# Norm of the input and projection to x, B, C, dt as one stage by halves of the tokens

## The chip, the cores and the metric

One Trainium2 chip, all 8 cores, each with its own sequence and its own 16 decode samples; the cores exchange nothing. The time is the device time of the slowest core in microseconds (us). Five engines run side by side on a core, each with its own in-order instruction stream: TensorE (PE; its weight loads are PEld), VectorE (DVE), ScalarE (ACT), GpSimd (POOL) and SyncE (SP, which issues DMAs here). They are ordered by semaphores alone.

## The reference, cut

```python
u = rms_norm(x, norm_mix_w)                      # 2048 tokens + 16 samples per core, 1024 features
proj = u @ w_in
z, xbc, dt_raw, g_b, g_c, h = split(proj)        # xbc: 1536 features, dt_raw: 16
xbc, new_ssd_conv = causal_dwconv(xbc, st, ssd_conv_w, ssd_conv_b)   # 4 taps + bias
xs, bs, cs = split(silu(xbc))                    # 1024, 256, 256
dt = softplus(dt_raw + ssd_dt_bias)
# then: SSD scan over chunks of 128, gate by z, short conv, w_out, residual, ConvFFN, final norm
```

## The kernel before, in words

Everything is written by hand: each engine has one program function, and a semaphore wait stands ahead of each instruction that needs one. Stages are parted by `gate` (L372), at which all five engines wait for each other. The matmuls are bf16, the rest mostly float32. Features lie on the 128 partitions and tokens along the free side, after the input has been transposed once.

The change touches the first three stages. Stage 1 (gate 1): for 17 tiles of 128 tokens, SP loads `p1x` (three buffers), ACT squares with a row sum into `p1s`, POOL makes 1/rms by two small instructions (L655, L659), DVE scales (`p1n`), PE transposes 8 blocks into `p1T` and DVE copies them into `xnT`, the normed input by features. Stage 2 (gate 2): `wdt` is loaded, PE projects dt for all tokens, ACT makes softplus of it by Abs, Exp and Ln over 16x2064, DVE ends it, PE transposes it back to tokens and ACT and DVE store `dt_tok` and `da_tok`.

Stage 3 (gate 3): twelve feature tiles m (8 of x, 2 of B, 2 of C). For each, PE projects four blocks of 512 columns and the 16 samples out of six PSUM banks `p2b`; ACT copies them to `p2raw` (two buffers, 3 + 2048 columns); ACT makes tap 0 with the bias into `p2acc` (two buffers); DVE adds taps 1 to 3 as three 128x2048 instructions; ACT applies Silu; PE transposes 16 blocks of x and B back to tokens in `p2T`, and DVE copies them to `x_tok` or `B_tok`. Each engine's order is a loop over `it`: ACT does copy(it), tap 0(it-1), Silu(it-2); DVE does to_tokens(it-3), taps(it-1); PE does project(it), transposes(it-3). Weight tiles `wra` come through four buffers, issued by POOL, and the weights `wz` of the next stage with them. Behind gate 3 the mixer stage begins with the matmuls into `SG`.

Of the kernel before, what the change touches and what calls it, by code (L numbers as in the profile page):

```python
# [12 lines left out]
T = 2048  # L13
# [87 lines left out]
class Sbuf:  # L101
# [3 lines left out]
    def __init__(self, nc):  # L105
# [10 lines left out]
        def ring(name, n, shape, dt):  # L116
            return [put(name + "abcdefgh"[j], shape, dt) for j in range(n)]
# [165 lines left out]
class Psum:  # L283


    def __init__(self, nc):
# [4 lines left out]
        self.p1T = phase(("p1Ta", 512), ("p1Tb", 512))  # L291
        *self.p2b, self.p2T = phase(*[("p2b" + "abcdef"[j], 512) for j in range(6)], ("p2T", 1024))
# [9 lines left out]
class Sems:  # L302
# [3 lines left out]
    def __init__(self, nc):  # L306
# [9 lines left out]
        self.l_const, self.v_const, self.a_ca = sem("l_const"), sem("v_const"), sem("a_ca")  # L316
# [50 lines left out]
        self.p_p6b, self.v_p6y, self.a_p6sq, self.l_p6r, self.v_p6o = sem("p_p6b"), sem("v_p6y"), sem("a_p6sq"), sem("l_p6r"), sem("v_p6o")  # L367
# [122 lines left out]
def sync_program(e, d, b, s):  # L490

    for o, i in ((b.c_nssd, d.nssd_f), (b.c_d, d.d_h), (b.c_alog, d.alog_bc), (b.c_dtb, d.dtb), (b.c_cwx, d.cw_xbc),
                 (b.c_cbx, d.cb_xbc), (b.c_cws, d.cw_sc), (b.c_cwf, d.cw_ffn), (b.c_cbf, d.cb_ffn)):
        e.dma_start(out=o[:], in_=i).then_inc(s.d_const, 16)
    for o, i in ((b.raws_x, d.st_xbc_f), (b.raws_s, d.st_sc_f)):
        e.dma_start(out=o[:], in_=i).then_inc(s.d_raws, 16)
# [3 lines left out]
    e.dma_start(out=b.c_nmix[:], in_=d.nmix_bc).then_inc(s.d_norm, 16)  # L500

    for i in range(NT):
        if i >= 3:
            e.wait_ge(s.v_p1n, i - 2)
        e.dma_start(out=b.p1x[i % 3][0:rows(i), :], in_=d.x_rows(i)).then_inc(s.d_x[i % 3], 16)
    gate(e, s, 1)


    gate(e, s, 2)
    for m in range(12):  # L510
        e.wait_ge(s.a_p2b, p2_place_st(m) + 1)
# [27 lines left out]
    gate(e, s, 4)  # L539
# [62 lines left out]
    gate(e, s, 5)  # L602
# [13 lines left out]
    gate(e, s, 6)  # L616
# [18 lines left out]
def pool_program(e, d, b, s):  # L635
# [26 lines left out]
    for i in range(NT):  # L662
# [87 lines left out]
    gate(e, s, 4)  # L750
# [28 lines left out]
    gate(e, s, 5)  # L779
# [15 lines left out]
    gate(e, s, 6)  # L795
# [4 lines left out]
    for i in range(NT):  # L800
        e.wait_ge(s.a_p6sq, i + 1)
        if i >= 2:
            e.wait_ge(s.v_p6o, i - 1)
        rstd(rows(i), b.p6s[i % 2], b.p6r[i % 2], s.l_p6r, 1024)
        e.wait_ge(s.l_p6r, 2 * i + 1)
        power(rows(i), b.p6r[i % 2], s.l_p6r)


def tensor_program(e, b, ps, s):
# [8 lines left out]
    e.wait_ge(s.v_const, 1)  # L818
    for i in range(NT):
        n = rows(i)  # L820
        e.wait_ge(s.v_p1n, i + 1)
        if i >= 2:
            e.wait_ge(s.v_xnT, i - 1)
        pv = ps.p1T[i % 2][:].bitcast(BF16)
        for k in range(8):
            last = e.transpose(pv[:, k * 128:k * 128 + n], b.p1n[i % 3][0:n, k * 128:(k + 1) * 128], b.ident_b[0:n, 0:n])
        last.then_inc(s.p_p1T, 1)
    gate(e, s, 1)


    e.wait_ge(s.v_xnT, NT)
    e.wait_ge(s.d_wdt, 16)
    for nb in range(5):
        project(b.wdt, b.xnT, ps.p2b[nb], nb, 16, s.p_p2b)
    e.wait_ge(s.v_dt, 1)
    for c in range(NCH):
        last = e.transpose(ps.p2b[5][:, c * 16:(c + 1) * 16], b.dtT[0:16, c * 128:(c + 1) * 128], b.ident_f[0:16, 0:16])
    last.then_inc(s.p_p2b, 1)
    gate(e, s, 2)

    def p2_bank(place):

        e.wait_ge(s.a_p2b, place - 5)
        return ps.p2b[place % 6]

    def xbc(m):
        wait_tile(e, s, m)
        for nb in range(5):
            project(b.wra[m % 4], b.xnT, p2_bank(p2_place(m, nb)), nb, 128, s.p_p2b)
# [16 lines left out]
    for it in range(15):
        if it < 12:
            xbc(it)
        if 0 <= it - 3 < 10:
            xbc_to_tokens(it - 3)  # L870
        if 0 <= it - 1 < 12:
            xbc_state(it - 1)
# [174 lines left out]
    gate(e, s, 4)  # L1047
# [65 lines left out]
    gate(e, s, 5)  # L1113
# [830 lines left out]
```

## Time and profile before

| | us |
|---|---|
| runs of the kernel before | 1399.28, 1401.49, 1428.62; median 1401.49 |
| the profiled execution | 1393.35, span of its slowest core 1392.2 |
| input norm, up to gate 1 | 64.6 |
| dt, up to gate 2 | 24.5 |
| x, B, C, up to gate 3 | 167.7 |
| mixer, up to its gate | 398.5 |

The three stages that change are 256.8 us, 18% of the span. The granted clock of TensorE has a mean of 0.92 on both dies. In rows of the trace the first number is the start in us from the span's start, the second the time busy; `[3.35 <-ACT ...]` is the idle time ahead of the row and what ended it.

### The profile page before, as it was taken

Reading aid. Unit: us, or ns where it says so; the run is one execution under the profiler, and the core shown is the slowest. Engines: PE = TensorE matmul, PEld = TensorE weight load, DVE = VectorE, ACT = ScalarE, POOL = GpSimd, SP = SyncE. Lnnn points to the kernel's source line nnn. Section 1 sums busy time; section 2 is a strip of 40 time slices with the busy share of each in tenths; the row PEclk is TensorE's granted clock in tenths of the full one; section 3 lists DMA queues with packets and bytes.
Section 4 is the critical chain, followed back from the end, with each engine's and each line's share of the span. In section 5 each row is a group of like instructions: output and inputs, shape, how many; then the busy total and the mean of one; then the engine's idle time right before and its main releaser. Section 6 shows DMA issues by size and latency. Waiting matters only on the chain.

```text
span 1392.2 us, 17679 instructions; the slowest of 8 cores (1382.3 to 1392.2 us)
## 1 busy us (share of the span) xinstructions
PE 1067.3 (77%) x5937; PEld 502.7 (36%) x5937; DVE 726.6 (52%) x702; ACT 533.0 (38%) x757; POOL 268.1 (19%) x308
## 2 busy tenths in 40 slices
PE   1358774488797988871799969989999893099996
PEld 1223332243343434330344434444444441044442
DVE  3604777487877878740599614454444543022222
ACT  2335554366566565623123325434444341000111
POOL 2201000134434443400366210000000000000000
PEclk9979998699999999995899989999999997599998
DMA  6415100230120112065699432222222212822232
GB/s 166 127 31 91 24 8 1 41 16 9 24 16 9 23 24 17 8 73 149 200 324 318 143 63 31 39 31 36 34 34 36 31 24 50 152 77 105 98 114 80
DMA packets 37896, 100.06 MB, mean 72 GB/s; under 512 B 7712, under 2 KB 9728, under 8 KB 36880
## 3 DMA queue, kind: packets, MB, share of 16 engines
q0 software_dynamic: 13392, 30.97, 15.6%
q1 hardware_dynamic: 24416, 67.95, 15.5%
q8 instruction: 51, 0.84, 0.3%
q14 instruction: 37, 0.30, 0.1%
HBM read 103.39 MB, written 26.92 MB: 94 GB/s over the span
## 4 chain that ended last, share of the span: by engine, by line
PE 52%; DVE 14%; DMA 11%; ACT 9%; issue 8%; POOL 2%; SPq 2%; ACTq 1%; DVEq 0%; POOLq 0%
DVE p2acca L1503 3%; DVE p2accb L1503 3%; PE p5ua L814 3%; PE p5ub L814 3%; PE p5uc L814 3%; PE p5gb L814 3%; PE p5gd L814 3%; PE p5ga L814 3%; PE p5ud L814 3%; DMA wd<-w_down_t 3%; PE p5gc L814 3%; PE p6ba L1175 3%; PE Ra L814 2%; PE p6bd L1175 2%; PE p6bc L1175 2%
## 5 line engine op out<-in xcount | busy, mean ns | idle before, releaser
L1503 DVE SCALAR_TENSOR_TENSOR p5acca<-p5rawa,c_cwf,p5acca 128x2048 f32<-128x2048 f32 x22 | 51.7, 2351 | 113.0 <-ACT p5acca L1182 111.5
L1503 DVE SCALAR_TENSOR_TENSOR p5accb<-p5rawb,c_cwf,p5accb 128x2048 f32<-128x2048 f32 x22 | 51.7, 2351 | 83.1 <-ACT p5accb L1182 82.0
L1175 PE MATMUL p6ba<-wd,hff 128*128 128x512 bf16 (+1 forms) x198 | 45.7, 388 | 48.7 <-DMA wd<-w_down_t 48.7
L1503 DVE SCALAR_TENSOR_TENSOR p2acca<-p2rawa,c_cwx,p2acca 128x2048 f32<-128x2048 f32 x18 | 42.3, 2351 | 42.3 <-ACT p2acca L1182 41.0
L1182 ACT ACTIVATE p6ja<-p6ya 128x1024 bf16<-128x1024 f32 (+1 forms) x9 | 9.5, 1057 | 125.4 <-DVE p6ya L1500 125.4
L1182 ACT ACT_TABLE_LOAD x36 | 46.2, 1283 | 19.6 <-DMA c_cbf<-cb_ffn 7.7
L1503 DVE SCALAR_TENSOR_TENSOR p2accb<-p2rawb,c_cwx,p2accb 128x2048 f32<-128x2048 f32 x18 | 42.3, 2350 | 18.5 <-ACT p2accb L1182 17.3
L708 POOL TENSOR_TENSOR xdd<-x_tok,dec_all 128x1024 bf16<-128x1024 bf16 x16 | 34.9, 2183 | 67.7 <-DVE x_tok L1497 67.7
L1503 DVE SCALAR_TENSOR_TENSOR acca<-u,c_cws,acca 128x512 f32<-128x512 f32 x32 | 46.1, 1439 | 2.9 <-ACT acca L1182 1.0
L695 POOL TENSOR_TENSOR tD<-x_tok,c_d 128x1024 bf16<-128x1024 bf16 x16 | 30.4, 1900 | 85.6 <-PE Y L985 83.2
L1175 PEld LDWEIGHTS p6ba<-wd,hff 128*128 128x128 bf16 (+1 forms) x198 | 19.4, 99 | 73.6 <-issue 51.3
L1503 DVE SCALAR_TENSOR_TENSOR accb<-u,c_cws,accb 128x512 f32<-128x512 f32 x32 | 43.7, 1366 | 2.7 <-ACT accb L1182 1.0
L1175 PE MATMUL p6bb<-wd,hff 128*128 128x512 bf16 (+1 forms) x198 | 44.2, 379 | 0.0
L1175 PE MATMUL p6bd<-wd,hff 128*128 128x512 bf16 x176 | 39.3, 379 | 0.0
L1175 PE MATMUL p6bc<-wd,hff 128*128 128x512 bf16 x176 | 39.3, 379 | 0.0
L1500 DVE TENSOR_TENSOR p6ya<-p6ba,p6xa 128x512 f32<-128x512 f32 x3 | 2.1, 691 | 65.6 <-PE p6ba L1175 55.9
L1182 ACT ACTIVATE p6jb<-p6yb 128x1024 bf16<-128x1024 f32 x8 | 8.5, 1057 | 70.6 <-DVE p6yb L1500 70.6
L762 POOL TENSOR_TENSOR oba<-dtx_q,B_q 128x1024 f32<-128x1024 f32 x8 | 17.6, 2198 | 83.2 <-DMA C_q<-scr_C 76.7
L1055 PE MATMUL p4sa<-ident_f,xs_T 128*16 128x128 f32 x8 | 2.0, 406 | 36.7 <-SPq L372 36.7
L1182 ACT ACTIVATE yn<-t 128x512 bf16<-128x512 f32 x32 | 19.9, 622 | 23.9 <-DVE t L1497 23.9
L702 POOL TENSOR_TENSOR hT<-hT,dec_all 128x1024 f32<-128x1024 f32 x15 | 28.7, 1912 | 0.1
L814 PE MATMUL p5ga<-xn2T,wrca 128*128 128x512 bf16 (+1 forms) x96 | 22.8, 382 | 6.5 <-DMA wrca<-w_ffn_t 6.5
(613 smaller groups left out, 2596.3 us busy)
## 6 DMA issues: line engine op xcount, KB each, us to landing
wd<-w_down_t POOLq DMA_DIRECT2D x5, 1024.0 KB, 24.3
ssm_s<-oba SPq DMA_DIRECT2D x8, 512.0 KB, 5.8
ssm_s<-obb SPq DMA_DIRECT2D x8, 512.0 KB, 5.5
y_p<-p6oa SPq DMA_DIRECT2D x8, 512.0 KB, 2.9
y_p<-p6ob SPq DMA_DIRECT2D x8, 512.0 KB, 2.9
p1xa<-xp SPq DMA_DIRECT2D x6, 512.0 KB, 4.4
p4xa<-xp SPq DMA_DIRECT2D x6, 512.0 KB, 6.5
x_d<-p4ya SPq DMA_DIRECT2D x6, 512.0 KB, 3.4
```

Source lines behind the costliest of these rows:

```text
L695: e.tensor_tensor(out=heads(b.tD[:]), in0=heads(b.x_tok[:, c, :]), in1=b.c_d[:].unsqueeze(2).to_broadcast([128, 16, 64]), op=ALU.mult).the ...
L702: e.tensor_tensor(out=heads(b.hT[:]), in0=heads(b.hT[:]), in1=per_head(c, 1), op=ALU.mult).then_inc(s.l_hT, 1)
L708: e.tensor_tensor(out=heads(b.xdd[:]), in0=heads(b.x_tok[:, c, :]), in1=per_head(c, 0), op=ALU.mult).then_inc(s.l_xdd, 1)
L762: e.tensor_tensor(out=b.ob[i % 2][:].rearrange("p (r n) -> p r n", r=8), in0=bc3(b.dtx_q[:, i * 8:i * 8 + 8], 8, 128), in1=b.B_q[:].unsque ...
L814: last = e.matmul(out[0:cols, 0:n], lhsT=w[:, k, 0:cols], rhs=src[:, k, c0:c0 + n], start=(k == 0), stop=(k == 7))
L1055: last = e.transpose(ps.p4s[q % 2][0:NS, j * 128:j * 128 + cols], src, b.ident_f[0:cols, 0:cols])
L1175: last = e.matmul(bank[0:n, :], lhsT=b.hff[:, k, c0:c0 + n], rhs=b.wd[:, k, hf * 512:(hf + 1) * 512], start=(k == 0), stop=(k == NFT - 1))
L1182: e.activation(out=out, in_=in_, func=func, **kw).then_inc(sem, 1)
L1500: e.tensor_tensor(out=out, in0=in0, in1=in1, op=ALU.add).then_inc(sem, 1)
L1503: e.scalar_tensor_tensor(out=out, in0=in0, scalar=scalar, in1=in1, op0=ALU.mult, op1=op1).then_inc(sem, 1)
```

## The change

Gates 1 and 2 are gone: stages 1 to 3 are one stage. Its work on x, B and C is in 24 units of 128 features by 1024 tokens: units 0 to 11 take tokens 0 to 1023, units 12 to 23 the rest. Each unit has one pair of PSUM banks (`PJ`, three pairs), one `raw` and one `xacc` buffer (three each). All 12 weight tiles stay in SBUF. Ahead of unit 0 stand the norm and transposes of token tiles 0 to 7; tiles 8 to 16 are done one per turn beside units 0 to 9. The projection of dt stands between units 11 and 12, its softplus behind unit 23. Samples are projected once, behind unit 23. The three columns that a unit of the second half needs from the first are kept by two small POOL copies (`tail`, `head`). Copies of the transposed x and B to tokens go from DVE to ACT, now 20 of 1024 columns. `p1x` has four buffers; SP loads x tile 0 and the norm's weights first and the small constants behind x tile 7. The last rows before the convolution go out by 12 DMAs of single elements without a transpose. The later stages keep their instructions (a few semaphores are shared, and gates are numbered anew).

The order of the engines in the new loop over k, cut from the diff:

```diff
@@ tensor_program
+    for i in range(8):
+        normed_to_features1(i)
+    for k in range(27):
+        if k >= 3:
+            unit_to_tokens(k - 3)
+        if 1 <= k < 10:
+            normed_to_features1(7 + k)
+        if k == 12:
+            for q in range(3):
+                project_dt(q)
+        if k < 24:
+            project_unit(k)
+        if k == 23:
+            project_samples()
...
+    def unit_to_tokens(k):
...
+        e.wait_ge(s.a_sil, k + 1)
+        for c in range(8):
+            last = e.transpose(pv[:, c * 128:(c + 1) * 128], src[:, c * 128:(c + 1) * 128], b.ident_b[:])
@@ scalar_program
+    for i in range(8):
+        square1(i)
+    for k in range(27):
...
+        if k == 12:
+            for q in range(3):
+                dt_rows(q)
+        if k < 24:
+            raw_unit(k)
+        if k >= 3:
+            unit_tokens(k - 3)
+        if k < 9:
+            square1(8 + k)
+        if k < 24:
+            first_tap_unit(k)
+        if 2 <= k < 26:
+            silu_unit(k - 2)
...
+    def raw_unit(k):
+        e.wait_ge(s.p_raw, k + 1)
...
+    act(b.sp_a[:], b.dtT[:], AF.Abs, s.a_sp)
@@ vector_program
+    for k in range(25):
+        if k < 9:
+            norm1(8 + k)
+        if 1 <= k < 10:
+            normed_to_features1(7 + k)
+        if k >= 1:
+            taps_unit(k - 1)
```

TensorE in the kernel before, in the middle of the third stage. `p2b` are the banks of the projection, `wraa` to `wrad` the weight tiles, `p2T` the transposes of the tile three earlier:

```order
L814 MATMUL p2bd<-xnT,wraa 128x16 x7
L863 MATMUL p2T<-ident_b,p2accb 128x128 [waits a_p2sil,v_p2T]
L863 MATMUL p2T<-ident_b,p2accb 128x128 x15
L854 MATMUL p2be<-ident_f,p2rawb 3x128 [waits a_p2b]
L814 MATMUL p2bf<-xnT,wrab 128x512 [waits d_w1,a_p2b]
L814 MATMUL p2bf<-xnT,wrab 128x512 x7
L814 MATMUL p2ba<-xnT,wrab 128x512 [waits a_p2b]
L814 MATMUL p2ba<-xnT,wrab 128x512 x7
```

TensorE of the change, units 15 to 17. `xacca` and `xaccb` hold the Silu results of units 12 and 13:

```order
L914 MATMUL FTb<-ident_b,xacca 128x128 [waits a_xtok,a_sil]
L914 MATMUL FTb<-ident_b,xacca 128x128 x7
L902 MATMUL PJa<-xnT,wrad 128x512 [waits a_raw,v_xnT]
L902 MATMUL PJa<-xnT,wrad 128x512 x7
L902 MATMUL PJa<-xnT,wrad 128x512 [waits v_xnT]
L902 MATMUL PJa<-xnT,wrad 128x512 x7
L914 MATMUL FTa<-ident_b,xaccb 128x128 [waits a_xtok,a_sil]
L914 MATMUL FTa<-ident_b,xaccb 128x128 x7
L902 MATMUL PJb<-xnT,wrae 128x512 [waits a_raw,v_xnT]
```

Before, the transposes stood behind the projection of their turn; now the transposes of unit k-3 stand ahead of the projection of unit k, with the wait for their Silu.

ScalarE before, at the same place: four copies of 512 columns into `p2raw`, then tap 0 of the tile before, then the Silu two tiles back:

```order
L1182 ACTIVATE p2rawb<-p2bf 128x512 [waits v_p2acc,p_p2b]
L1182 ACTIVATE p2rawb<-p2ba 128x512 [waits p_p2b]
L1182 ACTIVATE p2rawb<-p2bb 128x512 [waits p_p2b]
L1182 ACTIVATE p2rawb<-p2bc 128x512 [waits p_p2b]
L1182 ACTIVATE raws_x<-p2bd 128x16 [waits p_p2b]
L1182 ACTIVATE p2acca<-p2rawa,c_cbx,c_cwx 128x2048 [waits a_p2b,a_p2sil,p_p2T]
```

ScalarE of the change, units 15 and 16, the turn of unit 15 beginning at `rawa`; `xaccb<-xaccb` is the Silu of unit 13:

```order
L1267 ACTIVATE rawa<-PJa 128x1024 [waits p_raw,v_xtap,l_tail]
L1267 ACTIVATE x_tok<-FTb 128x8x128 [waits p_xT]
L1267 ACTIVATE xacca<-rawa,c_cbx,c_cwx 128x1024 [waits a_raw,l_head,a_sil,p_xT]
L1267 ACTIVATE xaccb<-xaccb 128x1024 [waits v_xtap]
L1267 ACTIVATE rawb<-PJb 128x1024 [waits p_raw,v_xtap,l_tail]
L1267 ACTIVATE x_tok<-FTa 128x8x128 [waits p_xT]
```

One copy of 1024 columns stands where four of 512 did, tap 0 is now of the same unit as the copy, and the copy to tokens (DVE before) stands between the two.

## Rows read from the trace of the kernel before

**Rows 1.** By stage: length, busy PE, PEld, DVE, ACT, POOL; PEclk, DMA share, GB/s
```profile
0.00:64.60 64.60, 16.54 (x136) 12.68 (x136) 32.17 (x38) 20.93 (x36) 16.85 (x46) 1.00 0.57 157
64.60:89.10 24.50, 10.91 (x56) 5.31 (x56) 2.88 (x3) 9.02 (x9) 0.74 (x1) 0.85 0.01 1
89.10:256.80 167.70, 108.51 (x664) 53.97 (x664) 98.64 (x54) 76.87 (x101) 8.59 (x18) 0.86 0.19 33
```

**Rows 2.** The timeline within one turn of the third stage
```profile
172.02 7.26 DVE L1503 SCALAR_TENSOR_TENSOR p2accb<-p2rawb,c_cwx,p2accb 128x2048 f32<-128x2048 f32 x3 [3.23 <-ACT p2accb L1182]
180.17 3.20 PE L814 MATMUL p2bf<-xnT,wraa 128*128 128x512 bf16 x8 [3.35 <-ACT p2rawb L1182]
183.64 7.26 DVE L1503 SCALAR_TENSOR_TENSOR p2acca<-p2rawa,c_cwx,p2acca 128x2048 f32<-128x2048 f32 x3 [3.23 <-ACT p2acca L1182]
```

**Rows 3.** The timeline of TensorE: bursts behind a wait, mixer stage, then third stage
```profile
317.23 1.01 PE L999 MATMUL Rd<-ident_b,yn 128*128 128x128 bf16 x8 [4.86 <-ACT yn L1182]
322.73 0.28 PE L936 MATMUL Rc<-CT,BT 128*128 128x128 bf16 x2
...
562.13 1.01 PE L999 MATMUL Ra<-ident_b,yn 128*128 128x128 bf16 x8 [4.86 <-ACT yn L1182]
568.05 0.27 PE L936 MATMUL Rd<-CT,BT 128*128 128x128 bf16 x2
...
168.55 1.89 PE L814 MATMUL p2bf<-xnT,wrad 128*128 128x512 bf16 x8 [3.35 <-ACT p2rawa L1182]
172.00 1.89 PE L814 MATMUL p2bb<-xnT,wrad 128*128 128x512 bf16 x8
...
185.31 1.89 PE L814 MATMUL p2bb<-xnT,wraa 128*128 128x512 bf16 x8
```

**Rows 4.** Busy time by stretch, as in rows 1: 180 to 183 us
```profile
180.00:183.00 3.00, 2.83 (x8) 1.14 (x9) 0.42 (x1) 3.00 (x6) 0.00 (x0) 0.60 0.00 0
```

**Rows 5.** Groups by line and shape: count, busy us, mean ns, idle before
```profile
L1182 ACT ACTIVATE p2acca<-p2rawa,c_cbx,c_cwx 128x2048 f32<-128x2048 f32 x6 | 12.7, 2119 | 0.0
L1182 ACT ACTIVATE p2acca<-p2acca 128x2048 bf16<-128x2048 f32 x4 | 7.6, 1899 | 0.0
L1182 ACT ACTIVATE p1na<-p1xa 128x1024 bf16<-128x1024 f32 x6 | 6.3, 1057 | 18.8 <-DMA p1xa<-xp 15.8 <-POOL p1ra L659 1.7 <-POOL p1rb L659 1.3
L1182 ACT ACTIVATE x_tok<-Ra 128x1024 bf16<-128x1024 bf16 x6 | 6.0, 1008 | 0.0
L1182 ACT ACTIVATE acca<-u,c_cws 128x512 f32<-128x512 f32 x16 | 11.6, 723 | 26.3 <-DVE u L1497 22.5 <-issue 3.5
L1182 ACT ACT_TABLE_LOAD x36 | 46.2, 1283 | 19.6 <-DMA c_cbf<-cb_ffn 7.7 <-PE SG L887 5.1 <-PE Rb L957 3.8
```

**Rows 6.** The timeline of one tile of the input norm
```profile
25.49 1.06 ACT L1182 ACTIVATE p1na<-p1xa 128x1024 bf16<-128x1024 f32 x1 [3.28 <-DMA p1xa<-xp]
27.85 1.28 DVE L1503 SCALAR_TENSOR_TENSOR p1na<-p1xa,p1rb,c_nmix 128x1024 bf16<-128x1024 f32 x1 [1.38 <-POOL p1rb L659]
29.39 1.01 PE L826 MATMUL p1Tb<-ident_b,p1na 128*128 128x128 bf16 x8 [2.25 <-DVE p1na L1503]
```

**Rows 7.** The DMA table of 255 to 275 us: KB, median us to landing
```profile
wrba<-w_in_t POOLq DMA_DIRECT2D x1, 256.0 KB, 5.0
wrbe<-w_in_t POOLq DMA_DIRECT2D x1, 256.0 KB, 9.9
```

**Rows 8.** The timeline of dt's softplus and of the third stage's end
```profile
79.59 3.94 ACT L1182 ACTIVATE sp_a<-sp_a 16x2064 f32<-16x2064 f32 x2
83.64 2.30 DVE L1530 SCALAR_TENSOR_TENSOR dtT<-dtT,sp_a 16x2064 f32<-16x2064 f32 x1 [19.06 <-ACT sp_a L1182]
86.08 1.86 PE L837 MATMUL p2bf<-ident_f,dtT 16*128 16x16 f32 x16 [9.34 <-DVE dtT L1530]
...
254.19 0.59 ACT L1182 ACTIVATE p2sx<-p2bc 16x512 f32<-16x512 f32 x1 [1.73 <-DMA xbc_s<-p2sx]
256.86 1.19 PE L885 MATMUL SG<-da_tok,lst_f 128*128 128x256 f32 x2 [20.77 <-SPq L372]
```

More of the change, by code:

```diff
@@ L824, in tensor_program, with project_unit @@
-        pv = ps.p1T[i % 2][:].bitcast(BF16)
         for k in range(8):
             last = e.transpose(pv[:, k * 128:k * 128 + n], b.p1n[i % 3][0:n, k * 128:(k + 1) * 128], b.ident_b[0:n, 0:n])
[L827 to L834, printed above, removed]
+        last.then_inc(s.p_nT, 1)
+    def project_unit(k):
+        half, m = divmod(k, 12)
+        out = pair("unit", k)
+        if k < 12:
+            e.wait_ge(s.d_w[m % 4], 16 * (m // 4 + 1))
+        for nb in range(2):
+            e.wait_ge(s.v_xnT, half * 8 + 4 * nb + 4)
+            c0 = half * 1024 + nb * 512
+            for kk in range(8):
+                last = e.matmul(out[:, nb * 512:(nb + 1) * 512], lhsT=b.wra[m][:, kk, :], rhs=b.xnT[:, kk, c0:c0 + 512],
+                                start=(kk == 0), stop=(kk == 7))
+        last.then_inc(s.p_raw, 1)
@@ new lines, in unit_to_tokens, with project_dt @@
+    def unit_to_tokens(k):
+        half, m = divmod(k, 12)
+        if m >= 10:
+            return
+        pv = turn("x", k)[:].bitcast(BF16)
+        src = b.xacc[k % 3][:].bitcast(BF16)[:, 0:1024] if m < 8 else b.BT[:, m - 8, half * 1024:(half + 1) * 1024]
+        e.wait_ge(s.a_sil, k + 1)
+        for c in range(8):
+            last = e.transpose(pv[:, c * 128:(c + 1) * 128], src[:, c * 128:(c + 1) * 128], b.ident_b[:])
+        last.then_inc(s.p_xT, 1)
+    def project_dt(q):
+        out = pair("dt", q)
+        if q == 0:
+            e.wait_ge(s.d_wdt, 16)
+        if q == 2:
+            e.wait_ge(s.v_xnT, NT)
+        for nb in range(2 if q < 2 else 1):
+            c0, n = (q * 1024 + nb * 512, 512) if q < 2 else (T, NS)
+            for kk in range(8):
+                last = e.matmul(out[0:16, nb * 512:nb * 512 + n], lhsT=b.wdt[:, kk, :], rhs=b.xnT[:, kk, c0:c0 + n],
+                                start=(kk == 0), stop=(kk == 7))
+        last.then_inc(s.p_dt, 1)
@@ new lines, in project_samples @@
+    def project_samples():
+        out = pair("samples", 0)
+        for m in range(12):
+            for kk in range(8):
+                last = e.matmul(out[:, m * NS:(m + 1) * NS], lhsT=b.wra[m][:, kk, :], rhs=b.xnT[:, kk, T:TT],
+                                start=(kk == 0), stop=(kk == 7))
+        last.then_inc(s.p_xsm, 1)
+    e.wait_ge(s.v_const, 1)
+    for i in range(8):
[12 more added lines that the diff above has]
+            project_samples()
@@ L835, in tensor_program @@
+    bank = turn("dt", 0)
     e.wait_ge(s.v_dt, 1)
     for c in range(NCH):
[L837 to L849, printed above, removed]
@@ L866, in tensor_program @@
[L866 to L872, printed above, removed]
+        last = e.transpose(bank[:, c * 16:(c + 1) * 16], b.dtT[0:16, c * 128:(c + 1) * 128], b.ident_f[0:16, 0:16])
+    last.then_inc(s.p_dt, 1)
     for q in range(3):
-        bank = p2_bank(p2_place_sx(q))
-        e.wait_ge(s.a_p2b, p2_place(11, 4) + 1)
+        bank = turn("sx", q)
+        e.wait_ge(s.a_xsm, 1)
@@ new lines, in first_tap_unit, with silu_unit @@
+    def first_tap_unit(k):
+        m = k % 12
+        e.wait_ge(s.a_raw, k + 1)
+        e.wait_ge(s.l_head, min(k + 1, 3) if k < 12 else k - 8)
+        if k >= 3:
+            e.wait_ge(s.a_sil, k - 2)
+            if (k - 3) % 12 < 8:
+                e.wait_ge(s.p_xT, FRONT_X.index(k - 3) + 1)
+        act(b.xacc[k % 3][:], b.raw[k % 3][:, 0:1024], AF.Identity, s.a_xtap, bias=b.c_cbx[:, m:m + 1], scale=b.c_cwx[:, m, 0:1])
+    def silu_unit(k):
+        half, m = divmod(k, 12)
+        cols = slice(half * 1024, (half + 1) * 1024)
+        if m < 8:
+            out = b.xacc[k % 3][:].bitcast(BF16)[:, 0:1024]
+        elif m < 10:
+            out = b.BT[:, m - 8, cols]
+        else:
+            out = b.CT[:, m - 10, cols]
+        e.wait_ge(s.v_xtap, 3 * (k + 1))
+        act(out, b.xacc[k % 3][:], AF.Silu, s.a_sil)
```

454 lines of the change are left out of this document (225 added, 229 removed).

## The prediction, made before the changed kernel ran

> **What bounds the kernel now.** I read the busy time by stage first. The three stages that change take 64.6, 24.5 and 167.7 us, together 256.8, and in none of them is an engine full: DVE has 98.6 of 167.7 us in the third, PE 108.5 [rows 1]. So waits set each stage, and I went to the timeline. In the third stage a turn (one feature tile) lasts 11.62 us: DVE's taps start at 172.02 and again at 183.64. DVE adds three taps (7.26 us), then stands for 3.23 us, because both `p2raw` buffers are taken: ACT may copy the next tile only when the taps end, and tap 0 stands behind the copies in its order. PE waits for those copies 3.35 us in every other turn [rows 2]. The first stage is a chain too: DMA into one of three buffers, square, POOL, scale, transpose; from the square's start to PE it is 3.90 us (25.49 to 29.39) [rows 6]. The second is serial, with PE idle for 9.34 us ahead of its last transposes [rows 8].
>
> **What goes.** Gates 1 and 2, the wait for `wdt`, and the wait for the first weight tiles behind gate 2: TensorE is busy 10.9 of 24.5 us in the second stage. DVE loses its 10 copies to tokens. Three buffers let DVE run ahead, and no block of 2048 columns has to be complete. If only busy time counted, a unit would cost DVE 3 x (1.28 + 0.10) = 4.15 us, with the 1.28 of a 1024 column instruction [rows 6] and the 0.10 by which three of 2.35 us make 7.26 [rows 2].
>
> **What comes: a loop through two engines.** The order rows settle more than the buffers do. PE runs transposes(k-3), then projection(k). Transposes(k-3) wait for Silu(k-3). ACT runs Silu(k-3) at the end of turn k-1, behind its copy `raw`(k-1), and this waits for projection(k-1). So projection(k) waits for nearly a whole turn of ACT after projection(k-1), however many buffers there are: PE and ACT take turns. Before, the transposes stood behind the projection of their turn, and could not hold it up.
>
> The length of one turn, from the end of a projection to the end of the next:
> - A hand-over between engines is 0.26 (DVE ends at 27.85 + 1.28 = 29.13, PE starts at 29.39) [rows 6]. `raw` of 1024 columns and the copy to tokens 1.01 each (nearest row: ACT's copy of 1024 columns out of PSUM, `x_tok<-Ra`), tap 0 1.17 (between 0.72 for 512 and 2.12 for 2048 columns), Silu 1.03 (half of 1.90 and a fixed part of about 0.1) [rows 5]. Successive ACT instructions overlap by some 0.1, so 0.26 + 0.92 + 0.92 + 1.07 + 1.03, and nearly 0.26 back to PE: 4.45 us in which PE stands.
> - PE: 16 matmuls of 512 columns 3.45 (168.55 to 172.00) [rows 3], 8 transposes of 128 columns a quarter of that each, 0.44. Sum 8.34 us.
>
> **TensorE's clock in that loop.** The same burst, 8 transposes and 16 matmuls of 512, stands in the mixer stage behind waits of 4.0 to 4.9 us. It takes 5.50 us there (317.23 to 322.73) and 5.92 in the last of five (562.13 to 568.05), not 3.9 [rows 3]: 1.6 to 2.0 lost. In the third stage 16 matmuls behind 3.35 us of idling take 5.14 (180.17 to 185.31) in four of five cases, and 3.45 in the one at 168.55 [rows 2, 3]. The granted clock says why: 0.60 over 180 to 183 us, so mostly the 1.2 GHz level, after PE had stood [rows 4]. The ten lose 1.5 on average, the five nearest to my 4.45 us of idling 1.7, which I take; between 0 (the one) and 2.1 (the most of the ten is 2.0). A plain turn is then 10.0 us.
>
> The Trainium skill, "TensorE: Matmul & The Clock Gate", section "HAM oscillation", has a loop of bursts and waits fall back to the lower clock in every turn. By that all 19 turns below lose, by these rows nine in ten; the sums would differ by 19 x 0.17 = 3 us. The trace agrees in nine of ten cases.
>
> **Turns 1 to 9** also carry a tile of the norm: ACT's square adds 1.05 (`p1na`) [rows 5], PE's transposes 0.44: 9.85, with a clock loss of 1.85 (idling 5.5 us, longer than any of the five) 11.7. POOL and DVE's part (3.90 from the square's start to PE) ends as the Silu does, so it hides. In turns 1 and 2 there is no Silu yet: 0.26 + 0.92 + 3.90 + 0.44 + 3.45 = 9.0, with the clock 10.9. DVE's load there, 1.9 for a tile of the norm (32.2 us for 17 tiles [rows 1]) and 4.15, is 6.1 and lies under all of these.
>
> **The sum of the new stage** (from the span's start):
> - To the start of projection 0: the first x tile is now issued ahead of the constants, but 8 x tiles, the norm's weights and some 10 weight tiles now share the DMA engines. Five weight tiles issued 0.52 us apart land 5.0 to 9.9 us after issue, so one each 1.75 us [rows 7]; 19 such make 33. If DVE's 1.9 a tile set the pace behind a first tile that reaches it at 10, it would be 27 with the last hand-overs. I take 31; bounds 27 and 36.
> - Projection 0, slow at first as at 180.17: 5.2, ends at 36.
> - Turns 1, 2: 21.8. Turns 3 to 9: 81.9. Turns 10, 11: 20.0. Ends at 160.
> - dt: 4.9 to reach it, 32 matmuls of 512 columns and 8 of 16, partly slow, 8.5, then projections 12 to 14 follow each other (units 10 and 11 are of C and have no transposes to wait for) 10.4: 184. Unit 15 waits for Silu 12: 8. Ends at 192.
> - Turns 16 to 23: 8 x 10.0 = 80, ends at 272.
> - The tail, which the second stage once had in the open and now has again: `raw`, copy, tap 0 3.3, taps 4.2, Silu 1.1, Abs 1.9, table load 1.28 [rows 5], Exp and Ln 3.94 and a small Exp 0.2, DVE 2.3, 16 transposes 1.9 [rows 8], `dt_tok` and three sample copies, each of the last two behind a DMA (1.73 + 0.59) 5.6, gate and start of `SG` 2.1 (254.8 to 256.86) [rows 8], hand-overs 0.5: 28. Ends at 300.
>
> 300 against 256.8: **43 us more**. The other stages are untouched. The sum is made against the profiled execution, 1393.35, and gives 1436; the median shown is 8 us higher (1401.49), and on it it gives 1445. I say 1443.
>
> What is costed at nothing: POOL's `head` and `tail` copies (three columns; they may wait for a DVE instruction of 1.28 us, but their users come a turn later), the 12 DMAs of single elements (issued 26 us before the gate), the first Silu's table load (1.3 once, if uncovered), constants (needed only at unit 0's tap).
>
> **Rivals.**
> - *The loop without the clock loss.* PE stays at 2.4 GHz: turns of 8.34 and 9.85, start at 29: 261, 4 us more, 1400 to 1415 with the error of my ACT terms. For it: one case of ten. Against: nine.
> - *Faster, by overlap.* If transposes(k-3) never found their Silu late, the busiest engine would set the turn: DVE 6.3 in nine turns, ACT or DVE 4.2 in fourteen. Then 36 + 57 + 59 + dt 7 + tail 28 = 187, 70 us less: 1325 to 1335. It decides below an average turn of 8.5 us over the 19 looped ones (now 10.7), as 19 x 2.2 are the 43. Against: the order rows; a wait ahead on PE holds all behind it.
> - *Longer still.* Each burst loses 2.1, ACT's instructions do not overlap (0.3 a turn), and the start takes 36: 19 x 0.7 + 5 = 18 more, 1461.
>
> **Numbers.** Forecast 0.74, clock kept 0.13, overlap 0.06, longer 0.07. The forecast's own spread, 1427 to 1458, comes from ACT's terms (0.3 in 19 turns, 6) and the start (5) and the base (8). For 8 in 10: 1418 to 1463, which takes a part of the clock rival and the longer one. Two per cent, 28 us, is about what a measurement of this kernel tells from no change. Faster 0.06; same 0.14 (clock kept, and the low edge); slower 0.80.
>
> **What would show it.** Right: in the changed profile PE's transposes of `xacc` wait for ACT's Silu 4 to 5 us in each turn, turns of 10 us in the second half and near 12 in the first, DVE busy 4.2 of 10, a granted clock well under 0.9 in the stage, the first `SG` matmul near 300. Wrong: turns near 4 to 6 us (the loop is not there), or of 8.3 with 16 matmuls in 3.45 (the clock kept), or a start of projection 0 outside 27 to 36, or later stages that move.

## The result, and the profile after

| | us |
|---|---|
| runs of the changed kernel | 1478.17 to 1484.44, median 1483.04 of 4 |
| runs of the kernel before beside them | 1399.28 to 1428.62, median 1400.96 of 4 |
| ratio | 1.0584, 95% interval 1.0552 to 1.0616 |
| the profiled execution | span 1483.3 (before 1392.2) |

Slower, by 82 us. The forecast was 1443 with a range of 1418 to 1463: its direction held, its size did not. In what follows a median can hold a disturbed run; the ratios leave those out.

The span grew by 91 us, and the first `SG` matmul, where the mixer stage begins, came at 341.48 instead of 256.86 [rows 8]: 84.6 of the 91 lie ahead of it. The rest, 6.5 us, is no more than the later stages scatter: from `SG` to the end are 1132 to 1144 us in the undisturbed profiles of the kernels below (before 1135, changed 1142). So the place to look is the new stage. Busy time by stretch, columns as in [rows 1], cut where unit 0 is copied, where dt begins and ends, and where the last unit is copied:

```profile
0.00:44.41 44.41, 13.83 (x79) 8.34 (x80) 15.68 (x19) 10.48 (x17) 16.06 (x44) 1.00 0.97 221
44.41:171.47 127.06, 69.19 (x315) 33.23 (x320) 58.04 (x51) 48.77 (x57) 9.94 (x32) 0.79 0.17 41
171.47:205.59 34.12, 25.48 (x118) 10.94 (x120) 15.23 (x12) 16.59 (x18) 2.55 (x9) 0.90 0.09 16
205.59:287.22 81.63, 45.82 (x203) 19.76 (x208) 30.82 (x24) 32.06 (x32) 2.78 (x16) 0.81 0.00 1
287.22:341.48 54.26, 7.48 (x125) 5.60 (x121) 9.58 (x15) 18.08 (x19) 0.18 (x1) 0.55 0.87 2
```

Read the last columns first. In the loop (second and fourth line) no engine is much over half busy (PE has 45.8 of 81.6 us) and the granted clock is 0.79 and 0.81, where the old third stage had 0.86 [rows 1]: the engines wait for each other. The DMA share adds up the time of every packet over the 16 DMA engines, and as packets overlap, it can pass 1. In the last line most engines are nearly idle, yet the DMA share is 0.87 at 2 GB/s: many packets with almost nothing in them. In the first line it is 0.97 at 221 GB/s.

**A plain turn**, from the timeline of the changed kernel, PE, ACT and DVE:

```profile
267.01 1.02 ACT L1267 ACTIVATE rawa<-PJa 128x1024 f32<-128x1024 f32 x1 [6.10 <-PE PJa L902]
267.93 1.02 ACT L1267 ACTIVATE x_tok<-FTb 128x1024 bf16<-128x1024 bf16 x1
268.83 1.24 ACT L1267 ACTIVATE xacca<-rawa,c_cbx,c_cwx 128x1024 f32<-128x1024 f32 x1
269.96 1.05 ACT L1267 ACTIVATE xaccb<-xaccb 128x1024 bf16<-128x1024 f32 x1
270.17 4.06 DVE L1592 SCALAR_TENSOR_TENSOR xacca<-rawa,c_cwx,xacca 128x1024 f32<-128x1024 f32 x3 [6.05 <-ACT xacca L1267]
271.16 0.61 PE L914 MATMUL FTa<-ident_b,xaccb 128*128 128x128 bf16 x8 [4.36 <-ACT xaccb L1267]
271.61 5.30 PE L902 MATMUL PJb<-xnT,wrak 128*128 128x512 bf16 x16
277.12 1.02 ACT L1267 ACTIVATE rawb<-PJb 128x1024 f32<-128x1024 f32 x1 [6.10 <-PE PJb L902]
```

ACT works for 4.0 us while PE stands for 4.36, then PE works for 5.8 while ACT stands for 6.10, and 267.01 to 277.12 is 10.11 us. DVE, busy 4.06 of it, waits for both. That is the loop of the prediction, which had 4.45 us of PE's idling and a turn of 10.0.

**A norm turn**, the same view (of POOL, DVE and PE some rows; one of the sixteen matmuls has no record):

```profile
104.72 0.55 POOL L679 TENSOR_TENSOR p1rb<-p1rb,mhalf 128x1 f32<-128x1 f32 x1
...
105.37 1.28 DVE L1592 SCALAR_TENSOR_TENSOR p1nb<-p1xb,p1rb,c_nmix 128x1024 bf16<-128x1024 f32 x1 [5.63 <-POOL p1rb L679]
...
106.37 1.01 PE L914 MATMUL FTa<-ident_b,xacca 128*128 128x128 bf16 x8 [5.39 <-ACT xacca L1267]
...
107.51 1.01 PE L890 MATMUL FTb<-ident_b,p1nb 128*128 128x128 bf16 x8
...
108.74 4.79 PE L902 MATMUL PJa<-xnT,wrag 128*128 128x512 bf16 x15 [0.22 <-issue]
```

PE stands for 5.39 us and starts when the Silu is done; DVE's scaling of the norm tile ends at 106.65, just behind that.

**The tail.** Timeline of the end of the new stage, SP's queue, ACT and PE:

```profile
288.63 14.34 SPq L532 DMA_DIRECT2D xbc_p<-tails  x12
...
308.27 0.59 ACT L1267 ACTIVATE p2sx<-FTa 16x512 f32<-16x512 f32 x1 [0.57 <-PE FTa L962]
308.93 30.87 SPq L536 DMA_DIRECT2D xbc_s<-p2sx  x3
336.52 0.59 ACT L1267 ACTIVATE p2sx<-FTb 16x512 f32<-16x512 f32 x1 [27.66 <-DMA xbc_s<-p2sx]
338.83 0.59 ACT L1267 ACTIVATE p2sx<-FTa 16x512 f32<-16x512 f32 x1 [1.73 <-DMA xbc_s<-p2sx]
...
341.48 1.19 PE L970 MATMUL SG<-da_tok,lst_f 128*128 128x256 f32 x2 [31.27 <-SPq L370]
```

The second `p2sx` waits 27.66 us for the DMA of the first, where before such a wait was 1.73 [rows 8]. Ahead of that DMA, on the same queue, stand the 12 DMAs of single elements. Two stretches show the DMA share (next to last column), and the DMA view of 285 to 345 us the packets of SP's queue:

```profile
295.00:320.00 25.00, 4.67 (x28) 3.00 (x28) 5.73 (x12) 8.82 (x9) 0.00 (x0) 0.50 1.70 1
330.00:336.50 6.50, 0.00 (x0) 0.00 (x0) 0.00 (x0) 0.00 (x0) 0.00 (x0) 0.50 0.00 0
```

```profile
q1 hardware_dynamic: 4896, 0.12, 77.9%
```

12 x 128 x 3 elements are 4608, so each has a packet of its own. But the packets are not the whole wait: from 330 us on the share is 0.00, and ACT stands until 336.52.

**The start.** Timeline of ACT, POOL and DVE ahead of the loop:

```profile
10.33 0.19 ACT L1267 ACTIVATION_READ_ACCUMULATOR p1nb<-p1xb 128x1 f32 x1
...
14.64 0.61 POOL L693 DMA_DIRECT2D wrae<-w_in_t  x1 [6.48 <-DMA wraa<-w_in_t]
15.33 0.18 POOL L675 TENSOR_SCALAR p1rb<-p1sb 128x1 f32<-128x1 f32 x1
...
16.32 1.28 DVE L1592 SCALAR_TENSOR_TENSOR p1nb<-p1xb,p1rb,c_nmix 128x1024 bf16<-128x1024 f32 x1 [6.77 <-POOL p1rb L679]
```

ACT had squared tile 1 by 10.5, but POOL stood at a wait for the first weight tile before it might issue the fifth, and tile 1's two small instructions stood behind it. For tiles 5 to 7 ACT waited for x itself (5.93 us for tile 5, then 2.62 and 2.28). Projection 0's long run of matmuls starts at 38.58, not at 31.

### The profile page after: what moved, and what is told of

It reads as the page before. It is cut to its first block, busy times and chain, and to the rows that moved or that the text cites. A ratio compares the mean times of both kernels' runs of the same rounds, so it can differ in the third digit from the quotient of the medians.

```text
span 1483.3 us, 17715 instructions; the slowest of 8 cores (1470.7 to 1483.3 us)
## 1 busy us (share of the span) xinstructions
PE 1088.7 (73%) x5817; PEld 509.2 (34%) x5925; DVE 724.7 (49%) x728; ACT 551.9 (37%) x753; POOL 273.1 (18%) x345
## 4 chain that ended last, share of the span: by engine, by line
PE 48%; DMA 13%; DVE 12%; issue 11%; ACT 10%; POOL 2%; SPq 1%; ACTq 1%; DVEq 0%; POOLq 0%
PE p5ub L854 3%; PE p5ua L854 3%; PE p5uc L854 3%; PE p5gb L854 3%; PE p5gd L854 3%; PE p5ud L854 3%; PE p5ga L854 3%; DMA wd<-w_down_t 2%; PE p5gc L854 2%; PE PJb L902 2%; PE PJa L902 2%; PE PJc L902 2%; DMA xbc_s<-p2sx 2%; PE Ra L854 2%; PE p6ba L1260 2%
## 5 line engine op out<-in xcount | busy, mean ns | idle before, releaser
L1592 DVE SCALAR_TENSOR_TENSOR xacca<-rawa,c_cwx,xacca 128x1024 f32<-128x1024 f32 x24 | 30.8, 1283 | 33.7 <-ACT xacca L1267 32.1
L1592 DVE SCALAR_TENSOR_TENSOR xaccc<-rawc,c_cwx,xaccc 128x1024 f32<-128x1024 f32 x24 | 30.8, 1283 | 26.2 <-ACT xaccc L1267 24.2
L1592 DVE SCALAR_TENSOR_TENSOR xaccb<-rawb,c_cwx,xaccb 128x1024 f32<-128x1024 f32 x24 | 30.8, 1282 | 26.1 <-ACT xaccb L1267 24.5
```

The source lines that it names most:

```text
L1592: e.scalar_tensor_tensor(out=out, in0=in0, scalar=scalar, in1=in1, op0=ALU.mult, op1=op1).then_inc(sem, 1)
```

## The experiments

Each was run beside the kernel before, whose own median was 1396 to 1408 in those runs. Start of unit k means the start of its `raw` copy on ACT.

**1 and 2. The DMAs of single elements.** `no_elem` leaves them and their wait out; `half_elem` leaves out six of them, as shown. So the last rows before the convolution are not written, or half of them.

```diff
-    for m in range(12):
+    for m in range(6):
         e.dma_start(out=d.xbc_p[...], in_=b.tails[:, m, :], allow_slow_non_contiguous=True)
```

> The changed kernel without the 12 DMAs that write the last three rows of x, B, C before the convolution by single elements (so this output stays unwritten), and without the wait for them. Queue theory: these 4608 packets of 4 bytes stand ahead of the first sample rows, whose DMA ACT waits for (27.66 us), so the wait falls to 1.73, the first SG matmul comes near 315.5 instead of 341.5, and the time falls by 26 us, to about 1457. Rival, the sample rows' own DMA is slow there or ACT's table load is: the wait stays and the time is that of the changed kernel, 1483.

> Six of the 12 single-element DMAs (half of that output stays unwritten). Queue theory, with the cost by packet: the twelve keep the queue busy for some 45 us from 288.6, so six are done near 311, two us after the first sample rows are issued at 308.9: the wait of 27.66 falls to about 4 to 6 us and 22 to 24 us of the 26 come back. If instead one of them is slow as such, or the cost is fixed, it stays above 20 us.

The second `p2sx` of `no_elem`, and then of `half_elem`, in the timeline:

```profile
309.20 0.59 ACT L1263 ACTIVATE p2sx<-FTb 16x512 f32<-16x512 f32 x1 [1.78 <-DMA xbc_s<-p2sx]
```

```profile
315.90 0.59 ACT L1267 ACTIVATE p2sx<-FTb 16x512 f32<-16x512 f32 x1 [8.68 <-DMA xbc_s<-p2sx]
```

`no_elem`: median 1452.69, ratio 1.0442 (1.0345 to 1.054), first `SG` at 314.22. The wait fell from 27.66 to 1.78 and `SG` moved by 27.3 us. `half_elem`: 1459.3 in one run, `SG` at 320.86, a wait of 8.68, above the 4 to 6 expected. So these DMAs are the cause, and their price is not proportional: the last six cost (27.66 - 8.68) / 6 = 3.2 us each, and most of the first six lay under the softplus of dt.

What ACT waits for is told best by `half_elem`: its stretches, its DMA issues, and the time from issue to landing of the six:

```profile
297.00:307.00 10.00, 3.28 (x24) 2.61 (x24) 3.23 (x5) 5.03 (x7) 0.00 (x0) 0.50 0.00 0
309.00:310.00 1.00, 0.00 (x0) 0.00 (x0) 0.79 (x3) 0.00 (x0) 0.00 (x0) 0.50 0.14 33
310.00:316.00 6.00, 0.00 (x0) 0.00 (x0) 0.16 (x1) 0.10 (x1) 0.00 (x0) 0.50 0.00 0
```

```profile
xbc_p<-tails SPq DMA_DIRECT2D x6, 1.5 KB, 18.5
DMA to landing us min/median/max: 10.3/18.5/23.7
```

From 297 us on the share is 0.00: the packets of the six are over. Then the 32 KB of the first samples move between 309 and 310 us (33 GB/s). ACT still stood until 315.90. The six DMAs, issued from 287.0 to 290.2, land 10.3 to 23.7 us later, the first at 297.3 and the last at 314.0, one each 3.3 us, and the sample DMA is reported landed only behind the last. So there the price is in the landing of these DMAs, not in the time that their packets are recorded on the DMA engines. What holds a landing for 3.3 us no run shows, nor whether a DMA of another queue would have been held.

**3. TensorE's order.** `pe_order` puts both transposes of a turn behind its projection; nothing else changes.

```diff
     for k in range(27):
-        if k >= 3:
-            unit_to_tokens(k - 3)
-        if 1 <= k < 10:
-            normed_to_features1(7 + k)
         ...
             project_samples()
+        if k >= 3:
+            unit_to_tokens(k - 3)
+        if 1 <= k < 10:
+            normed_to_features1(7 + k)
```

> The changed kernel with one edit: in turn k TensorE projects unit k first and transposes Silu(k-3) and the norm tile after it. Loop theory: Silu and the norm are no longer between two projections, so the turn falls from 10.1 and 12.2 us to what the busiest engine needs, near 4.4 us in plain turns (ACT, DVE) and 6.4 with a tile of the norm (DVE); about 115 us less, near 1367, TensorE's granted clock in the stage above 0.9. Rival, the buffers set the turn (raw and xacc are freed by the taps three units back): the turn stays above 8 us and the gain is under 40 us.

Median 1362.35, ratio 0.9727 (0.9607 to 0.9847): faster than the kernel before, with the slow DMAs still in it; whether by two per cent the interval leaves open. Unit 23 starts at 162.16 instead of 287.22, `SG` at 207.31, 134 us earlier, more than the 115 expected. Busy time by stretch from unit 16 to unit 23, and PE and ACT in the timeline there:

```profile
132.57:162.16 29.59, 28.14 (x167) 13.54 (x169) 27.59 (x22) 28.07 (x28) 6.37 (x14) 1.00 0.01 2
```

```profile
136.61 1.03 ACT L1267 ACTIVATE rawc<-PJc 128x1024 f32<-128x1024 f32 x1
136.72 0.61 PE L914 MATMUL FTb<-ident_b,xaccc 128*128 128x128 bf16 x8 [0.32 <-ACT xaccc L1267]
137.16 3.62 PE L902 MATMUL PJa<-xnT,wrag 128*128 128x512 bf16 x16
...
140.99 1.02 ACT L1267 ACTIVATE rawa<-PJa 128x1024 f32<-128x1024 f32 x1 [0.37 <-PE PJa L902]
```

Seven turns take 29.59 us, 4.2 each against 10.1, and PE, DVE and ACT are each 93 to 95% busy. The same 16 matmuls take 3.62 instead of 5.30, at a granted clock of 1.00. The place of the transposes made the loop, and with the loop the clock loss went too.

**4. The clock by itself.** `warm` keeps the order and adds 18 matmuls of 512 columns into the pair that the next projection overwrites, in turns 3 to 11 and 15 to 23, ahead of the wait for the Silu.

```diff
+        if 3 <= k < 24 and k not in (12, 13, 14):
+            spare = pair("unit", k)
+            for kk in range(18):
+                e.matmul(spare[:, ...512], lhsT=b.wra[0][:, kk % 8, :], rhs=b.xnT[:, kk % 8, 0:512], ...)
         if k >= 3:
             unit_to_tokens(k - 3)
```

> The changed kernel with 18 spare matmuls of 512 columns ahead of the transposes in turns 3 to 11 and 15 to 23, written to the pair of PSUM banks that the next projection overwrites, so TensorE works through most of the 4.4 to 5.4 us in which it waited. Clock theory: the bursts then run at 2.4 GHz, 3.45 us for 16 matmuls instead of 5.2, plain turns 8.4 instead of 10.1, turns with the norm near 10.3, about 30 us less (1450). Rival, the bursts are slow for another reason (contention with the weight or x loads, the hand-over): turns stay at 10.1 or grow, no gain.

PE in its timeline (L945 are the spare matmuls), and its busy time by stretch:

```profile
229.70 4.05 PE L945 MATMUL PJa<-xnT,wraa 128*128 128x512 bf16 x18
234.24 0.61 PE L914 MATMUL FTb<-ident_b,xacca 128*128 128x128 bf16 x8 [0.48 <-ACT xacca L1272]
234.68 3.62 PE L902 MATMUL PJa<-xnT,wraj 128*128 128x512 bf16 x16
...
242.66 0.61 PE L914 MATMUL FTa<-ident_b,xaccb 128*128 128x128 bf16 x8 [0.48 <-ACT xaccb L1272]
```

```profile
205.00:255.00 50.00, 46.84 (x250) 21.84 (x249) 23.12 (x18) 23.61 (x24) 2.09 (x12) 1.00 0.00 1
```

Median 1446.34, ratio 1.0343 (1.0241 to 1.0446). Work that computes nothing makes the kernel some 35 us shorter (`SG` at 307.17 for 341.48): a plain turn is 234.24 to 242.66, 8.42 us, for 10.11, at a clock of 1.00 for 0.81. The 1.7 us of the prediction is the whole clock term, and 8.42 stands beside its turn without the loss, 8.34.

The norm turns of `warm`, turns 3 to 9 as a stretch and PE in one of them:

```profile
63.38:138.44 75.06, 61.83 (x354) 29.59 (x353) 40.24 (x37) 34.44 (x42) 6.69 (x22) 0.98 0.14 36
```

```profile
99.44 0.61 PE L914 MATMUL FTa<-ident_b,xacca 128*128 128x128 bf16 x8 [1.52 <-ACT xacca L1272]
100.57 0.61 PE L890 MATMUL FTb<-ident_b,p1nb 128*128 128x128 bf16 x8 [0.52 <-DVE xnT L1614]
```

Seven turns in 75.06 us are 10.7 each, for 12.2: there the clock gives back 1.5 us a turn. Between the two groups of transposes PE stands 0.52 us for DVE, which has to empty the bank `FTb` behind its scaling of the norm tile.

**5 and 6. Which wait sets the norm turns.** `x_behind` moves only the transposes of unit k-3 behind the projection, `norm_behind` only those of the norm tile. The diff is that of `x_behind`; `norm_behind` moves the other two lines instead.

```diff
-        if k >= 3:
-            unit_to_tokens(k - 3)
         if 1 <= k < 10:
             normed_to_features1(7 + k)
         ...
             project_samples()
+        if k >= 3:
+            unit_to_tokens(k - 3)
```

> Only the transposes of unit k-3 move behind projection(k) on TensorE; the norm tile's transposes of turns 1 to 9 stay ahead of it. Theory (the loop runs through the Silu of unit k-3): turns 10 to 23 fall to 4.0 to 4.5 us as in pe_order, some 10 turns less 6 us each, about 60 to 70 us in all. In turns 1 to 9 the norm tile ahead of the projection is a second loop (square of the tile behind raw and copy on ScalarE, then POOL, VectorE, then TensorE): about 7 to 9 us a turn against 4.8 to 7.9 in pe_order, since the square of a tile is issued a turn ahead. First SG row near 225 to 240, 1380 to 1395. Rival (only the Silu wait matters and the norm wait hides): turns 1 to 9 equal those of pe_order, SG at 207, 1362. Rival (moving the transposes only shifts the wait to the banks): turns stay above 7, over 1420.

> The other half of pe_order: only the norm tile's transposes move behind projection(k), those of unit k-3 stay ahead of it. Theory (two loops of nearly one length lie side by side in the norm turns: one through the Silu of unit k-3, one through square, POOL and VectorE of the tile, as x_behind kept 10.5 to 13.6 us in turns 1 to 9): turns 3 to 9 stay at 10.5 to 12.7 us since the Silu loop with the square in it is left (5.4 idle of PE and a burst of some 5.5), turns 1 and 2, which have no Silu, fall to 3.5 to 5.5; plain turns stay at 10.1; first SG row 10 to 20 us below that of the changed kernel, 322 to 332, 1463 to 1474. Rival (the norm's loop is the one that sets the norm turns): turns 3 to 9 fall under 9 us, SG below 310, under 1455.

Mean of turns 3 to 9, from the starts of units 2 and 9, beside a plain turn:

| kernel | units 2 and 9 start at | turns 3 to 9 | plain turn | ratio, interval |
|---|---|---|---|---|
| changed | 65.96, 151.26 | 12.2 | 10.1 | 1.0584, above |
| `x_behind` | 65.74, 154.26 | 12.6 | 4.2 | 1.0011 (0.9963 to 1.0059) |
| `norm_behind` | 52.96, 133.21 | 11.5 | 10.1 | 1.0428 (1.0385 to 1.047) |
| `pe_order` | 51.48, 95.13 | 6.2 | 4.2 | 0.9727 (0.9607 to 0.9847) |

In turns 3 to 9, taking one wait away gains 0.7 us a turn or nothing; taking both gains 6. Two loops of nearly one length lie side by side there. In `x_behind` the one through the norm shows alone:

```profile
69.01 1.28 DVE L1592 SCALAR_TENSOR_TENSOR p1nb<-p1xc,p1ra,c_nmix 128x1024 bf16<-128x1024 f32 x1 [4.68 <-POOL p1ra L679]
70.21 0.68 DVE L1609 COPY xnT<-FTb 128x1024 bf16<-128x1024 bf16 x1
...
71.15 1.01 PE L890 MATMUL FTb<-ident_b,p1nb 128*128 128x128 bf16 x8 [5.50 <-DVE xnT L1609]
```

My expectation for `x_behind`, 7 to 9 us in turns 1 to 9, was a miss: I had left out that the square of tile 8+k stands behind `raw`(k) and so behind projection(k), as Silu does. Its plain turns held, and `SG` came at 266.82 instead of 225 to 240. `norm_behind`'s expectation held for the turns; `SG` at 319.00 and the median of 1459.59 lie just under its ranges.

**7. The tails through TensorE.** `tails_T` replaces the 12 DMAs by one transpose of `tails` on PE, one copy on ACT and one DMA of 36 rows of 512 bytes.

```diff
-    for m in range(12):
-        e.dma_start(out=d.xbc_p[...], in_=b.tails[:, m, :], allow_slow_non_contiguous=True)
+    e.dma_start(out=d.xbc_p.rearrange("r (m p) -> (r m) p", p=128), in_=b.p2t[:])
@@ tensor_program
+    e.transpose(bank[0:36, 0:128], b.tails[:].rearrange("p r m -> p (r m)"), b.ident_f[:])
@@ scalar_program
+    act(b.p2t[:], front_bank(ps, ("tl", 0))[0:36, 0:128], AF.Copy, s.a_dt)
```

> The 12 DMAs of single elements become one transpose on TensorE, one small copy on ScalarE and one DMA of 36 rows of 512 bytes. Theory (the queue of single elements held the sample copies): as without those DMAs, 1453, first SG row at 315 plus at most 1.5 for the transpose and copy, each wait of p2sx under 2.5 us. Rival (any DMA in that place holds them by its latency alone): p2sx waits 4 us or more, SG past 320.

Ratio 1.0381 (1.0305 to 1.0456), `SG` at 314.28, the later `p2sx` waits 1.74 and 1.72. It is the single elements, not a DMA in that place. On the base of the kernel before, 1401 x 1.0381 is 1454.

**8, 9 and 10. The start, and both cures together.** `both` is `pe_order` with `tails_T`. `w_later` is `both` with weight tiles 4 to 11 issued one per turn of the loop; `w_only` makes that last edit alone in the changed kernel.

```diff
     for i in range(8):
         rstd1(i)
-        load_x_tile(4 + i)
     ...
     for k in range(24):
+        if k < 8:
+            load_x_tile(4 + k)
```

> The order of pe_order and the transposed tails together. Theory (two independent losses): pe_order's first SG row at 207.3 less its p2sx wait of 18.5 down to under 2: SG at 190 to 192, 1340 to 1348 by the base of pe_order (1362 less 17 to 20); faster than the kernel before by 3.5 to 4.5 per cent. Rival (in the shorter stage the queue is busy with the next weights instead): wait stays above 8, over 1350.

> As both, and weight tiles 4 to 11 are issued by POOL one per turn of the loop instead of one per norm tile ahead of it. Theory (POOL waits in order on weight DMAs and those share the DMA engines with the x tiles, so the start of projection 0 is late): projection 0 starts at 29 to 32 instead of 38, and the end is 5 to 8 us earlier than both, 1335 to 1341. Rival (the start is set by the x tiles and the norm's chain, not by the weights): start stays at 36 to 38 and the time is that of both within 3 us. Rival (a weight tile issued later is late in the loop): start early but turns 4 to 8 wait for wra, no gain.

> The changed kernel with weight tiles 4 to 11 issued by POOL one per turn of the loop, nothing else changed. Theory (POOL's in-order waits on weight DMAs and their share of the DMA engines make projection 0 late, 38.6): projection 0 starts at 31.5 to 33, all turns as before, first SG row 5 to 7 us earlier, near 335, 1476 to 1478. Rival (in the slow loop a later weight tile is late): no gain.

| kernel | PE's long run of projection 0 | unit 0 | unit 23 | `SG` | ratio, interval |
|---|---|---|---|---|---|
| changed | 38.58 | 44.41 | 287.22 | 341.48 | 1.0584, above |
| `w_only` | 32.63 | 38.10 | 280.54 | 333.22 | 1.0525 (1.0479 to 1.057) |
| `both` | 37.03 | 42.21 | 161.05 | 189.55 | 0.9519 (0.9445 to 0.9594) |
| `w_later` | 31.94 | 36.92 | 155.89 | 184.46 | 0.9437 (0.9364 to 0.951) |

`SG` lies a little under what was expected of `both` (190 to 192) and of `w_only` (near 335). In both pairs the start is 5 to 6 us earlier and unit 23 5.2 to 6.7. `SG` comes 8.3 and 5.1 us earlier. The ratios of each pair overlap in their intervals, so the gain rests on the stretches, one profile each. The early weights did make the start late. The edit takes away two things at once, POOL's waits in the norm's chain and eight weight tiles among the x tiles, and no run parts them. The timeline of `w_later` shows what sets its norm turns, DVE, with 6.0 us of work (4.05 + 1.28 + 0.68) in 6.4 (56.43 to 62.81 between two scalings):

```profile
56.43 1.28 DVE L1600 SCALAR_TENSOR_TENSOR p1nc<-p1xd,p1rb,c_nmix 128x1024 bf16<-128x1024 f32 x1 [0.53 <-POOL p1rb L679]
...
58.23 4.05 DVE L1600 SCALAR_TENSOR_TENSOR xaccc<-rawc,c_cwx,xaccc 128x1024 f32<-128x1024 f32 x3
60.19 0.75 POOL L675 TENSOR_SCALAR p1ra<-p1sa 128x1 f32<-128x1 f32 x1 [3.18 <-ACT p1na L1273]
61.09 1.61 POOL L679 TENSOR_TENSOR p1ra<-p1ra,mhalf 128x1 f32<-128x1 f32 x1
...
62.81 1.28 DVE L1600 SCALAR_TENSOR_TENSOR p1na<-p1xa,p1ra,c_nmix 128x1024 bf16<-128x1024 f32 x1 [0.53 <-POOL p1ra L679]
```

`w_later` has a median of 1332.03 and is 5.6% faster than the kernel before by the ratio in the table, the fastest here (its interval overlaps that of `both`): its edits are a change of order on PE, one on POOL, and one small transpose.

## Why the prediction was right in its direction and wrong in its size

Its stretches against the changed kernel's:

| step | predicted | measured | difference |
|---|---|---|---|
| projection 0 ends (unit 0 starts) | 36 | 44.4 | +8.4 |
| turns 1, 2 | 21.8 | 21.5 | -0.3 |
| turns 3 to 9 | 81.9 | 85.3 | +3.4 |
| turns 10, 11 | 20.0 | 20.2 | +0.2 |
| dt and units 12 to 15 | 32 | 34.1 | +2.1 |
| turns 16 to 23 | 80 | 81.6 | +1.6 |
| tail | 28 | 54.3 | +26.3 |
| first `SG` | 300 | 341.5 | +41.5 |

**The loop: right.** PE's transposes wait 4.36 us for ACT in each plain turn (4.45 said) and the turn is 10.1 (10.0). `pe_order` is the test: with the order alone changed, six of ten microseconds go. The rival of overlap was priced with turns of 6.3 and 4.2 and 151 us from unit 0 to `SG` (187 less 36). `both`, in which the transposes no longer stand ahead of a projection, has 6.4 in most norm turns, 4.2 in plain ones, and 147.3 (189.55 less 42.21). It was a right price for another kernel.

**The clock: right in plain turns, too much in norm turns.** The 1.7 us is what `warm` gives back in a plain turn. In norm turns I took 1.85, and `warm` gives back 1.5 (12.2 to 10.7). The Trainium skill, "TensorE: Matmul & The Clock Gate", section "HAM oscillation", describes a loop of short bursts and waits that falls back to the lower clock in every turn. The trace agrees: 0.81 over eight plain turns, 1.00 once the waits are gone or filled.

**"POOL and DVE's part ends as the Silu does, so it hides": nearly.** It hides but for 0.5 to 0.7 us a turn: `norm_behind`, without that part ahead of the projection, has 11.5 for 12.2, and in `warm` PE stands 0.52 us for DVE within the burst. At the high clock a norm turn is 10.6 to 10.7 us and not 9.85. This error and that of the clock term have opposite signs, and it is luck that turns 3 to 9 came within 3.4 us.

**The failed step: "the 12 DMAs of single elements (issued 26 us before the gate)", costed at nothing.** I had looked at when they are issued, not at when they land, nor at what stands behind them on the same queue: the sample copies of `p2sx`, each of which I had priced behind a DMA of 1.73 [rows 8]. The wait became 27.66 us, as the DMAs land one each 3.2 to 3.3 us and the next on the queue only behind them. Runs 1, 2 and 7 show it three ways, and it is 26 of the 41 us; without it, in `tails_T`, the time is 1454, inside the range. The Trainium skill, "DMA: Bandwidth & Descriptors", section "Rules for kernel authors", says that a non-contiguous last dimension lowers to one descriptor per element and should be rearranged to be contiguous. The trace agrees: SP's queue has 4896 packets from 285 to 345 us with the twelve, 2496 with six and 96 with none, 400 for each DMA of 384 elements.

The kernel before has DMAs of this form too, eight of 256 elements (`sc_p<-u`), 31 to 54 us apart. The profile gives no landing for them, so they gave no price for twelve in a row. But no row excluded one either, and no upper bound was drawn.

**The start: mis-sized.** I took 31 with an upper bound of 36 for the start; it was 38.6. The working holds a slip: it counts 19 transfers of 1.75 us each, a figure of weight tiles of 256 KB [rows 7], but nine of them, the x tiles and the norm's weights, are of 512 KB. Counted by size they are 28 of 1.75, or 49 us, so the rate was too low as well, and the two errors partly cancel: the stretch to 44.41 moved 221 GB/s, a tile of 256 KB in 1.2 us. POOL's wait for weight tile 0 (6.48 us) in the norm's chain was not in the sum. `w_only` gets back 6.0 of the 7.6 us between 31 and 38.6.

**dt and units 12 to 15**, 2.1 over, was not tested apart.

## What to carry to other kernels

In a hand-written software pipeline, look at each wait in an engine's order and ask whether its producer can run before the instruction just behind that wait has run: if a consumer of unit k-3 stands ahead of the producer of unit k, more buffers do not help; moving it behind needed no other edit here. Before a DMA is costed at nothing, count its packets, ask when it lands and not only when it is issued, and read what waits behind it on the same queue; here a transpose first made the elements contiguous and took the wait away. And where two waits of nearly one length stand side by side, taking one away tells little: try both together.

## What was not expected of the hardware

- DMAs of 384 single elements of 4 bytes landed one each 3.2 to 3.3 us, in `half_elem` with a DMA share of 0.00 over the 10 us before the samples were issued; the next DMA on the queue, whose 32 KB had moved by 310, was reported landed only behind them (315.90).
- 18 spare matmuls a turn shortened a plain turn by 1.7 us, at a granted clock of 1.00 for 0.81; PE had been idle in their place.
- POOL's two small instructions on 128x1 took 0.18 us (15.33 in the start of the changed kernel) and 0.55 (104.72 in its norm turn) while DVE stood, and 0.75 and 1.61 with DVE adding taps, in the rows of `w_later` above. The Trainium skill, "SBUF — State Buffer", section "Who interferes with whom", says that a DVE instruction with two inputs in SBUF contends with a GpSimd instruction that reads SBUF, and calls the port pair that they share an exclusive lock. The row agrees: the first ends at 60.94, where by an estimate of 1.35 us a tap from 58.23 the second tap ends at 60.93, and the second ends at 62.70, behind the third tap (62.28). No run tests it apart.
